# Attention stage of an eight-core decoder trunk: scores' products one place ahead of the maxima, queries' and output products spread over the places

## What was changed

The scores' products become a unit of their own, "ss", which stands one place in front of the "as" that takes their maxima. VectorE alone walks a changed list: a "qq" or "oo" that stands between an "ss" and the next "as" is emptied behind that "as". The queries' and output products and the norms get fixed places instead of a spread within each phase, and the load of the next weights moves from place 55 to 59. The work itself is the same.

```diff
@@ -231,50 +231,51 @@
     order.append(Unit("load", part=ao))
     prev = []
     stream = []
-
-    def att(s):
-
-        out = []
-        for lag, stage in ((0, 0), (1, 1), (3, 2), (4, 3)):
-            if 0 <= s - lag < len(stream):
-                out.append(stream[s - lag][stage])
-        return out
-
     phases = [(T1[1], 0), (T1[1], 1), (T1[2], 0), (T1[2], 1), (T1[0], 0), (T1[3], 1), (T1[3], 0), (T1[4], 1), (T1[4], 0)]
     for t, kc in phases:
         for k in range(4 if t.ti == 0 else 8):
-            stream.append([Unit(x, t, k, part=ao, k=len(stream)) for x in ("as", "ar", "at", "av")])
+            stream.append([Unit(x, t, k, part=ao, k=len(stream)) for x in ("ss", "as", "ar", "at", "av")])
             for u in stream[-1]:
                 u.kc = kc
 
-    own_q = {0: (1,), 2: (1,), 5: (0,), 7: (0,)}
-    next_q = {1: (T1[2], (0,)), 3: (T1[0], (0, 1)), 4: (T1[3], (1,)), 6: (T1[4], (1,))}
-    o_proj = {2: T1[1], 4: T1[2], 5: T1[0], 7: T1[3]}
-    s = 0
-    for pi, (t, kc) in enumerate(phases):
-        n = 4 if t.ti == 0 else 8
-        fill = {k: [] for k in range(n)}
-        if pi in own_q:
-            for k, u in enumerate(q_units(t, own_q[pi])):
-                fill[k // 2].append(u)
-        if pi in next_q:
-            qs = q_units(*next_q[pi])
-            for k, u in enumerate(qs):
-                fill[k * n // len(qs)].append(u)
-        if pi in o_proj:
-            for k in range(8):
-                fill[3 + k * (n - 3) // 8].append(Unit("oo", o_proj[pi], k, ao))
-            hand_on((1, 2), o_proj[pi], 1)
-        if pi == 7:
-            fill[3].append(Unit("load", part=f11[0]))
-        main = []
-        for k in range(n):
-            main += att(s) + fill[k]
-            s += 1
-        emit(main)
-    for _ in range(4):
-        order.extend(att(s))
-        s += 1
+    def att(s):
+
+        return [stream[s - lag][stage] for lag, stage in ((-1, 0), (0, 1), (1, 2), (3, 3), (4, 4)) if 0 <= s - lag < len(stream)]
+
+
+
+    fill = {s: [] for s in range(len(stream) + 4)}
+
+    def put(units, places):
+        for u, s in zip(units, places):
+            fill[s].append(u)
+
+    rest = []
+    for step in sorted(later):
+        early, late = later.pop(step)
+        rest += early + late
+    put(rest, [k * 16 // len(rest) for k in range(len(rest))])
+    put(q_units(T1[1], (1,)), (0, 1, 3, 4))
+    put(q_units(T1[2], (0,)), (7, 9, 11, 13))
+    put(q_units(T1[2], (1,)), (15, 16, 17, 19))
+    put(q_units(T1[0], (0, 1)), (23, 23, 25, 25, 27, 27, 29, 29))
+    put(q_units(T1[3], (1,)), (31, 32, 32, 33))
+    put(q_units(T1[3], (0,)), (35, 36, 37, 39))
+    put(q_units(T1[4], (1,)), (43, 45, 47, 49))
+    put(q_units(T1[4], (0,)), (51, 52, 53, 55))
+    put([Unit("oo", T1[1], k, ao) for k in range(8)], (20, 22, 24, 26, 28, 30, 34, 34))
+    put([Unit("oo", T1[2], k, ao) for k in range(8)], (36, 38, 40, 42, 44, 46, 48, 50))
+    put([Unit("oo", T1[0], k, ao) for k in range(8)], (52, 52, 52, 52, 54, 54, 54, 54))
+    put([Unit("oo", T1[3], k, ao) for k in range(8)], (56, 58, 59, 60, 61, 62, 63, 64))
+    fill[59].append(Unit("load", part=f11[0]))
+    for x, sq_at, h_at in ((1, 36, 44), (2, 52, 60), (0, 60, 64), (3, 66, 71)):
+        sq, (rs, h) = squares(norms[1, 2], T1[x]), to_h(norms[1, 2], T1[x])
+        w = {1: 8, 2: 8, 0: 4, 3: 5}[x]
+        put(sq, [sq_at + k * w // 16 for k in range(16)])
+        put(rs + h, [h_at + (k * 8 // 9 if x in (1, 2) else 0) for k in range(9)])
+    order.append(stream[0][0])
+    for s in range(len(stream) + 4):
+        order.extend(att(s) + fill[s])
     prev = [Unit("oo", T1[4], k, ao) for k in range(8)]
     hand_on((1, 2), T1[4], 1)
     normal(f11, ffn_step, "final", lambda c: 0)
@@ -284,6 +285,22 @@
     return order, parts, ada_of
 
 
+def behind_maxima(order):
+
+    out, held, on = [], [], False
+    last = [n for n, u in enumerate(order) if u.kind == "as"][-1]
+    for n, u in enumerate(order):
+        on = u.kind == "ss" or on and n < last
+        if on and u.kind in ("qq", "oo"):
+            held.append(u)
+            continue
+        out.append(u)
+        if u.kind == "as":
+            out += held
+            held = []
+    return out
+
+
 def bank_use(u):
 
     if u.kind == "gu":
...
@@ -622,13 +639,16 @@
                     q_tbl[ti] = (len(q_tbl), n_q)
                 u.tbl, u.tbl_q = q_tbl[ti]
                 u.qfree = qt_u[u.i // 4 if ti else 0]
+            if u.kind == "ss":
+                s_of[u.k] = u.S
+                qt_u[u.kc if ti else 0] = u.S + 2
             if u.kind == "as":
-                qt_u[u.kc if ti else 0] = u.S + 2
+                u.S = s_of[u.k]
             if u.kind == "av":
 
                 pt_free[u.k] = u.dend = u.D + 1
-        sample_u = [u.S + 2 for u in order if u.kind == "as" and u.t.samp][-1]
-        before_s = [(u.G, u.U) for u in order if u.kind == "as"][0]
+        sample_u = [u.S + 2 for u in order if u.kind == "ss" and u.t.samp][-1]
+        before_s = [(u.G, u.U) for u in order if u.kind == "ss"][0]
         at_gate = [u.D + 1 for u in order if u.kind == "dn" and u.part["layer"] == 1 and u.part["which"] == 0][0]
 
         qn, q_seen = {}, 0
...
@@ -766,7 +786,7 @@
                     wait_h(u)
                     b = take_d(u.D)
                     mm8(b[:, :t.n], lambda kk: Wq[:, kk, u.i * 128:(u.i + 1) * 128], lambda kk: Hb[:, kk, t.c0:t.c0 + t.n]).then_inc(d_full, 1)
-                elif kind == "as":
+                elif kind == "ss":
                     bs = [take_s(u.S), take_s(u.S + 1)]
                     if u.k == 0:
                         e.wait_ge(k_done, kk_last.no)
@@ -956,7 +976,7 @@
             st += 1
             settle()
             gb_set = 0
-            for u in order:
+            for u in behind_maxima(order):
                 kind, t = u.kind, u.t
                 if kind == "ada":
                     ms = MODS[MODSLOT[u.norm.sub]]
```

More of the change, by code:

```diff
@@ L294, in bank_use @@
         return {"D": 1}
-    if u.kind == "as":
+    if u.kind == "ss":
         return {"S": 2}
@@ L488, in build @@
         pt_free = {}
-        part_end = {}
+        part_end, s_of = {}, {}
         d_bank, d_prev, d_last = {}, {}, {}
-        first_s = [n for n, u in enumerate(order) if u.kind == "as"][0]
+        first_s = [n for n, u in enumerate(order) if u.kind == "ss"][0]
         last_oo = [n for n, u in enumerate(order) if u.kind == "oo"][-1]
@@ L642, in build @@
                 ot_full[u.t.ti] = u.dend
-        s_last = [u.S + 2 for u in order if u.kind == "as"][-1]
+        s_last = [u.S + 2 for u in order if u.kind == "ss"][-1]
         kk_last = [u for u in order if u.kind == "kk"][-1]
```

## The program it belongs to

```python
D_MODEL, HEAD_DIM, N_HEADS, N_KV_HEADS, WINDOW = 1024, 64, 16, 4, 128

def _sink_attention(q, k, v, q_pos, k_pos, sinks):
    bt, nb, qb = q.shape[:3]
    qg = q.reshape(bt, nb, qb, N_KV_HEADS, GROUP, HEAD_DIM)
    s = jnp.einsum('bnqkgd,bnskd->bnkgqs', qg, k, preferred_element_type=jnp.float32) * (HEAD_DIM ** -0.5)
    ...
    s = jnp.where(mask[None, :, None, None], s, NEG)
    m = jnp.maximum(jnp.max(s, axis=-1, keepdims=True), sink)
    p = jnp.exp(s - m)
    denom = jnp.sum(p, axis=-1, keepdims=True) + jnp.exp(sink - m)
    p = (p / denom).astype(v.dtype)
    o = jnp.einsum('bnkgqs,bnskd->bnqkgd', p, v)
    return o.reshape(bt, nb * qb, N_HEADS * HEAD_DIM)

# layer 0: half FFN, short convolution, half FFN; then the shared k, v; layer 1, each part behind an RMSNorm with shift and scale:
x = x + 0.5 * g1 * _swiglu(h, w_gate, w_up, w_down)
q = _rope((h @ attn_w_q).reshape(bt, t, N_HEADS, HEAD_DIM), pos)
y = _window_attention(q, k, v, pos, k_buf, v_buf, sinks) @ attn_w_o
x = x + g2 * y
x = x + 0.5 * g3 * _swiglu(h, w_gate, w_up, w_down)
```

## Where the time went without the edit

| what | value |
|---|---|
| time, median of 3 runs | 3205.47 us |
| profiled execution, its own time / its span | 3202.78 us / 3201.2 us |
| spans of the 8 cores | 3196.2 to 3201.2 us |
| mean granted TensorE clock of the slowest core | 0.937 of full |
| TensorE busy, whole span | 2748.9 us (86%) |
| VectorE busy | 1667.9 us (52%) |
| ScalarE busy | 912.7 us (29%) |
| GpSimd busy | 341.8 us (11%) |

### One profiled run, no edit

One profiled execution on the slowest core, in us unless ns is written; L12 is line 12 of the kernel. 1 busy time (PEld: TensorE's weight loads), 2 busy tenths in 40 slices (PEclk: granted clock), 3 DMA queues, 4 the chain that ended last, 5 costly groups with the idle time before them and its releaser, 6 DMA issues.

```text
span 3201.2 us, 47894 instructions; the slowest of 8 cores (3196.2 to 3201.2 us)
## 1 busy us (share of the span) xinstructions
PE 2748.9 (86%) x15656; PEld 1336.3 (42%) x15656; DVE 1667.9 (52%) x3263; ACT 912.7 (29%) x1845; POOL 341.8 (11%) x354
## 2 busy tenths in 40 slices
PE   1589999969995899999878999996577568999997
PEld 0245544434442455454333444442233334444443
DVE  1354444457885444444655454444666764455446
ACT  2421111252125411111454111125555654111114
POOL 1000000000000000000011000001556540000000
PEclk9799999989997999999988999997688889999998
DMA  9333123212522344222202353430200022122203
GB/s 203 72 53 51 30 40 53 40 29 46 85 40 51 67 66 71 38 51 34 47 7 40 66 86 67 73 60 7 47 3 8 8 40 40 21 35 45 40 1 113
DMA packets 39247, 158.07 MB, mean 49 GB/s; under 512 B 3616, under 2 KB 7328, under 8 KB 29344
## 3 DMA queue, kind: packets, MB, share of 16 engines
q0 software_dynamic: 24336, 127.12, 23.8%
q1 hardware_dynamic: 14672, 27.88, 3.0%
HBM read 272.52 MB, written 13.51 MB: 89 GB/s over the span
## 4 chain that ended last, share of the span: by engine, by line
PE 72%; DVE 10%; issue 7%; ACT 7%; DMA 2%; POOL 2%; DVEq 1%; ACTq 0%; SPq 0%; POOLq 0%
PE bk L683 49%; PE bk L718 18%; DVE TMPA L990 2%; DVE X L936 2%; PE bk L752 2%; DMA X<-xin 2%; ACT adar L903 1%; ACT Hb L893 1%; DVE STAT L1142 1%; PE bk L735 1%; ACT sq L881 1%; PE bk L812 1%; DVE TMPA L1122 1%; POOL TMPA L1212 1%; ACT L886 1%
## 5 line engine op out<-in xcount | busy, mean ns | idle before, releaser
L683 PE MATMUL bk<-Hb,ring 128*128 128x512 bf16 (+2 forms) x8720 | 1814.5, 361 | 41.6 <-DVE TMPA L1122 11.8
L683 PEld LDWEIGHTS bk<-Hb,ring 128*128 128x128 bf16 x8720 | 824.7, 99 | 918.2 <-issue 129.4
L1020 DVE TENSOR_TENSOR ab<-sg,bk 128x512 bf16<-128x512 f32 (+2 forms) x440 | 273.1, 621 | 1031.0 <-PE bk L683 950.7
L718 PE MATMUL bk<-ab,ring 128*128 128x512 bf16 (+2 forms) x3520 | 755.3, 353 | 39.2 <-DVE X L936 24.8
L867 ACT ACTIVATE sg<-bk 128x512 f32<-128x512 f32 (+2 forms) x440 | 239.2, 544 | 1588.1 <-PE bk L683 1587.8
L936 DVE SCALAR_TENSOR_TENSOR X<-bk,Gb,X 128x512 f32<-128x512 f32 x768 | 568.2, 749 | 98.6 <-PE bk L718 46.5
L718 PEld LDWEIGHTS bk<-ab,ring 128*128 128x128 bf16 x3520 | 328.5, 98 | 389.2 <-issue 63.9
L752 PE MATMUL bk<-sq,ONES 128*128 128x512 bf16 (+2 forms) x280 | 108.4, 399 | 221.3 <-ACT sq L881 220.6
L893 ACT ACTIVATE Hb<-TMPA,MODALL,Ab 128x512 bf16<-128x512 f32 (+1 forms) x256 | 188.8, 769 | 174.7 <-DVE TMPA L990 166.4
L1203 POOL DMA_DIRECT2D adar<-wada x72 | 38.1, 530 | 1494.2 <-PE bk L683 1446.7
L881 ACT ACTIVATE sq<-X 128x512 bf16<-128x512 f32 (+2 forms) x280 | 155.3, 576 | 127.9 <-PE bk L752 87.3
(11 more groups left out here) (104 smaller groups left out, 1221.6 us busy)
## 6 DMA issues: line engine op xcount, KB each, us to landing
ring<-wffn POOLq DMA_DIRECT2D x60, 1024.0 KB, 16.7
adar<-wada POOLq DMA_DIRECT2D x74, 512.0 KB, 5.3
X<-xin SPq DMA_DIRECT2D x4, 2048.0 KB, 35.9
ring<-wconv POOLq DMA_DIRECT2D x8, 1024.0 KB, 14.1
y<-X SPq DMA_DIRECT2D x8, 1024.0 KB, 4.3
ring<-wffn POOLq DMA_DIRECT2D x12, 512.0 KB, 10.6
ring<-wada POOLq DMA_DIRECT2D x6, 512.0 KB, 16.8
adar<-rope SPq DMA_DIRECT2D x4, 512.0 KB, 4.0
```

The source lines that it names most:

```text
L683: ins = e.matmul(out, w(kk), mv(kk), start=kk == 0, stop=kk == 7)
L718: ins = e.matmul(b[:, :t.n], Wd[:, f, u.i * 128:(u.i + 1) * 128], AB[u.ab % 2][:, f, :t.n], start=f == 0, stop=f == F - 1)
L1020: e.tensor_tensor(out=AB[u.ab % 2][:, u.i, :t.n], in0=SG[u.sg % 2][:, :t.n], in1=bank("U", u.U)[:, :t.n], op=ALU.mult).then_inc(u_read, 1)
```

## Forecast, written ahead of the run

The attention stage was taken as bound by in-order engines waiting for each other; of 61.2 us of VectorE's waits for TensorE, 40 us were counted as gain, giving 3166 us, range 3135 to 3200.

## Measured

Change in run time: -0.51%.

The changed kernel takes 3189.77 us (median of 5 runs), the kernel before 3205.70 us beside it: a ratio of 0.9949, with a 95% interval of 0.9929 to 0.9968, so 16 us faster where 40 were forecast. The profiled execution took 3189.6 us. On the chip of the first three experiments single pairs of cores ran some 15 us longer at a lower granted clock in most runs of every kernel, so those three medians lie higher and are to be read by their ratios.

A forecast was written before the change was run, and what follows sets the result against it.

The forecast's parts named there:

- what bounds the stage: Attention stage: in-order engines wait for each other, VectorE and TensorE taking turns; 61.2 us of VectorE's waits can go.
- VectorE's busy 266 us is a floor: Attention stage, 400 us: VectorE's busy time limits the gain to about 134 us, and 61 fits under it.
- the same work remains: Attention stage: the work is unchanged, given as one reason for counting 40 us instead of 61.
- the third taken off: Attention stage: 61 us of removable waits cut to 40, as later emptying makes TensorE wait more for two product buffers.
- The forecast way to the other side: 68 places: products hold buffers 1.3 us longer, TensorE stalls 88 us at worst against 61 saved, 3232 us; slower 0.07.
- The clock: TensorE in the attention stage: if denser, it may be granted a clock above 0.82, adding a little.
- The norms put at the last place: Last place before the next FFN: the norm put there may cost a few us.

The follow-up runs named there:

- the first three experiments: Sink addition moved from VectorE to GpSimd in the changed kernel (3203.47 us) and the kernel before (3212.70); changed kernel with products emptied where they stand (3203.09).

## Looking back

### Why the prediction was too large: the removed waits came back as hold-ups by GpSimd

The attention stage in six kernels, on core 7, from the first maxima to the end of the last values' emptying. The idle time is the stage less VectorE's busy time:

| kernel | stage us | VectorE busy | VectorE idle | ratio to before |
|---|---|---|---|---|
| before | 409.8 | 270.0 | 139.8 | 1 |
| changed | 392.6 | 306.4 | 86.3 | 0.9949 |
| changed, products emptied by VectorE where they stand in the order, ahead of the maxima | 396.8 | 277.4 | 119.4 | 0.9944 |
| before, GpSimd scales an eighth of the columns | 401.1 | 257.0 | 144.1 | 0.9979 |
| changed, GpSimd scales an eighth of the columns | 348.7 | 253.5 | 95.2 | 0.9809 |
| changed, an eighth, emptied where they stand | 388.8 | 261.6 | 127.2 | 0.9940 |

**The main cause.** Forecast were 3166 us, measured 3189.8, where the kernel before takes 3205.7. The change took 53.5 us of idle time from VectorE (139.8 to 86.3) and gave 36.4 back as longer operations; 17 us of the stage and 16 us of the kernel remained. Since VectorE no longer waits for scores, its small operations behind the maxima, with two SBUF inputs, begin while GpSimd still scales the probabilities of an earlier place (1.92 us) or rotates a query, and they stand still until GpSimd's operation ends. The addition of the sink took 187 ns before and 670 after: 7 of its 68 instances began under an operation of GpSimd before, 22 after, and each of these ended within 0.03 us of that operation. With GpSimd's scaling cut to an eighth (430 ns instead of 1.92 us) the changed kernel took 3144.5 us instead of 3189.8, the same 22 additions took 0.30 us each instead of 1.73, and the change was worth 54.5 us instead of 16.

**Right: what bounds the stage.** The prediction said that VectorE and TensorE take turns, and that the change removes VectorE's waits for TensorE, 61.2 us: 22.9 before output products, 16.7 before queries' products and 21.6 before the maxima. In the trace after, none, 0.5 and 1.0 us of these are left. With the light scaling, where VectorE's operations are held up much less, the gain of 54.5 us comes near this sum; that it comes so near is in part chance, since some hold-up is left there (one of the small operations still takes 375 ns on average, 160 when free).

**Wrong: VectorE's busy time taken as fixed ("VectorE's busy 266 us is a floor", "the same work remains").** This is the step that failed: the sum put the growth of the busy time at nothing, and it was 36.4 us. The work was the same, 622 instructions in the stage, but its time was not: 270.0 to 306.4 us. The sign of it stood in the trace of before: the addition, the minimum and the sum, each on 128 x 4 elements, took 187, 294 and 333 ns on average but about 160 ns in the median, and a sum that began at 2304.34 us took 1.14 us and ended at 2305.48, with GpSimd's rotation of a query (2305.46):

```profile
...
2304.18 1.28 POOL L1230 TENSOR_TENSOR ab<-TMPA 128x512 bf16<-128x512 f32 x1
...
2304.34 1.14 DVE L1153 TENSOR_TENSOR STAT<-STAT 128x4 f32<-128x4 f32 x1
...
```

As long as VectorE waits for TensorE anyway, GpSimd finishes during the wait and the hold-up is hidden in it. With the scores ready, VectorE arrives early and meets it.

**Mis-sized for the wrong reason: the third taken off.** The 61 us were cut to 40 because TensorE would wait more often for its two product buffers (the prediction writes that it takes off "about two thirds, 40 us", but its 3166 us show that 40 us is what it keeps). It did wait more, 42.6 us for emptied products against 13.4. What these waits cost by themselves is not shown: with the products emptied where they stand in the order they fell to 9.7 us and the time stayed the same, but VectorE's waits for products came back there (36.0 us). They are not what took most of the gain: with the light scaling 28.7 us of them remained, and the change was worth 54.5 us. The forecast way to the other side, up to 88 us of such waits, did not come. The prediction did not name another wait of TensorE that grew, the one for ScalarE's exponentials, which free the score banks: 12.5 us before, 46.7 after.

**The clock added next to nothing.** The mean granted to TensorE was 0.82 of full in the stage after, 0.81 before; 0.86 with the light scaling, where TensorE had the same work in a shorter stage. The norms put at the last place, which the prediction feared might cost a few us, showed no loss that can be told apart: 17.2 us were won in the stage and 16 in all.

**What stays open.** The cut of the scaling shortens GpSimd's own queue as well as the hold-up; no run took away the one without the other. The grounds for naming the hold-up are that VectorE's waits put down to GpSimd stayed at 23.8 us, and TensorE's fell only from 9.1 to 6.9, while VectorE's busy time fell by 52.8. The higher clock of that kernel (0.86 against 0.82) came with 16 us less of TensorE's busy time; how much of the 45 us it carries is not shown. The move of the addition alone from VectorE to GpSimd gave no answer: the changed kernel then stood at 0.9918 of the time before (0.9876 to 0.9961) against 0.9949 without the move, and ScalarE waited 80.5 us for the addition.

### What to carry to other kernels

Before a wait of VectorE is counted as gain, look at what GpSimd does during it: an operation with two SBUF inputs that begins under an operation of GpSimd lasted here at least until that operation ended. Compare the mean duration of one small operation with its shortest in the trace, and group VectorE's operations by form before and after; busy time that grows with the same instructions can be a wait in disguise, as the 36.4 us were here. Before such an operation is moved to GpSimd, look at who waits for it behind GpSimd's queue: here ScalarE did, for 80.5 us.

### What the runs showed of the hardware that was not expected

VectorE operations on 128 x 4 elements with both inputs in SBUF took 0.16 us alone and 1.75 us when begun 0.16 us after a GpSimd operation of 1.89 us on SBUF; both ended within 0.02 us of each other. In turn, GpSimd's scaling took 2.29 us instead of 1.89 when VectorE's product of two 128 x 512 SBUF inputs had begun 0.15 us before it, and that product kept its 0.69 us:

```profile
...
2598.09 0.69 DVE L1010 TENSOR_TENSOR TMPA<-X,rs 128x512 f32<-128x512 f32 x1
...
2598.24 2.29 POOL L1269 TENSOR_TENSOR adar<-adar,STAT 128x1024 bf16<-128x1024 bf16 x1 [3.67 <-DVE STAT L1176]
...
```

Operations with one input in PSUM, and the reciprocal with one SBUF input, kept their 682 to 744 and 178 ns beside it. The Trainium skill, SBUF — State Buffer, section "Who interferes with whom", says that the two engines share a pair of SBUF ports and that an operation of VectorE with two SBUF inputs contends with a GpSimd operation that reads SBUF; its section "SBUF: two separate sides" says that whichever starts first gets the pair for the whole instruction. By that rule the addition ends with the scaling, and the trace agrees (2441.84 and 2441.82 us). The Trainium skill, SBUF — State Buffer, section "Who interferes with whom", also says that an operation with at most one SBUF input, outside two-port modes, does not contend; the trace agrees there too, with 680 to 683 ns for the maxima in the six kernels of the table.
